# A second norm applied behind the gate and up products, operands split during the output projection, and attention units in another order

### What does this kernel compute?

```python
h = rmsnorm(x, norm_mix)                      # 1024 features
# token mixer: HGRN2 heads, and attention over compressed blocks, selected blocks and a window
merged = sigmoid(mg_a) * (o_hg @ W_a) + sigmoid(mg_b) * (o_nsa @ W_b)
x = x + merged @ w_out
h2 = rmsnorm(x, norm_ffn)                     # x * rsqrt(mean(x*x) + eps) * norm_ffn
g, u = split(h2 @ w_gate_up)                  # 2816 features each
conv = causal_depthwise_conv3(g) + conv_b     # three taps along the tokens; its last inputs are an output
x = x + (gelu(conv) * u) @ w_down
```

### What was edited?

The parts `h_high` and `h_low` are now those of `xT` times the gain, without the norm, and are made tile by tile while the output projection runs. `square_sums` stands behind the first gate tile. VectorE multiplies each gate and up product by `rs` as it leaves its bank; ScalarE, which emptied the gate banks before, now reads the copy in SBUF, and makes `act_high`. In attention, a value projection is moved ahead of the transposes of the recurrent keys, the scores of unit 3 go behind the values of unit 1, and gate projections and the values of unit 3 move with them.

```diff
 # bank plan
-        out += [(f"g{j}", "A"), (f"u{j}", "V")]
+        out += [(f"g{j}", "V"), (f"u{j}", "V")]
 # TensorE
+                hgrn_values(0, l)
                 pe.wait_ge(kl_ready, len(LEVELS) + 1)
                 for h in range(HH):
                     bank = begin(AXR, f"krt{h}")
...
-                hgrn_values(0, l)
                 bank = begin(AXR, "kcm")
...
                 turned(1)
+                out_gate(2, l)
+                values(1)
                 scores(3)
-                values(1)
-                out_gate(2, l)
+                out_gate(3, l)
                 turned(2)
-                out_gate(3, l)
+                merge_gate(0, 0, l)
                 values(2)
...
                         turned(3)
-                        merge_gate(0, 0, l)
-                        values(3)
                     for c in (2 * hb, 2 * hb + 1):
...
+                    if hb == 0:
+                        values(3)
...
-                square_sums()
-
                 for j in range(NJ):
                     u = FFU + j
                     pe.wait_ge(w_low, u + 1)
                     split_tile(MM, f"g{j}", u, 0, h_high, h_low, (h_lo, 1) if j == 0 else None)
+                    if j == 0:
+                        square_sums()
                     split_tile(MM, f"u{j}", u, 1, h_high, h_low)
 # ScalarE
                 for m in range(KD):
                     sc.wait_ge(x_ready, m + 1)
+                    A(h_high[:, m, :], xT[:, m, :], ACT.Copy, scale=prm[:, 8 + m:9 + m]).then_inc(*st.up(h_hi))
                     A(sq[:, m, :], xT[:, m, :], ACT.Square).then_inc(*st.up(squares_x))
...
+                split(FFU + 1)
                 norm(st, (AB("norm2"), AXR.filled("norm2")), False)
-                for k in range(KD):
-                    sc.wait_ge(h_ready, KD + k + 1)
-                    A(h_high[:, k, :], hT[:, k, :], ACT.Copy).then_inc(*st.up(h_hi))
-                split(FFU + 1)
                 for j in range(NJ):
...
-                    A(gx[:, 2:2 + SEQ], bank[:, 0:SEQ], ACT.Copy)
...
-                    A(cv, bank[:, 0:T], ACT.Identity, bias=prm[:, 17 + j:18 + j],
...
+                    A(cv[:, 0:SEQ], gx[:, 2:2 + SEQ], ACT.Identity, **taps)
...
                     A(cv, cv, ACT.Gelu_apprx_tanh).then_inc(*st.up(gelu_ready))
+                    sc.wait_ge(gated_up, j + 1)
+                    A(act_high[:, j, :], cv, ACT.Copy).then_inc(*st.up(act_hi))
 # VectorE
+                def h_rest(k):
+
+                    ve.wait_ge(h_hi, k + 2)
+                    V.scalar_tensor_tensor(h_low[:, k, :], xT[:, k, :], prm[:, 8 + k:9 + k],
+                                           h_high[:, k, :].bitcast(F32), ALU.mult, ALU.subtract).then_inc(*st.up(h_lo))
+
                 for m in range(KD):
                     bank = take(MM, f"wo{m}")
                     V.tensor_tensor(xT[:, m, :], xT[:, m, :], bank[:, 0:T], ALU.add).then_inc(*st.up(x_ready))
...
+                    if m:
+                        h_rest(m - 1)
...
+                h_rest(KD - 1)
+                split(FFU + 1)
                 ve.wait_ge(rs_ready, 2)
-                for k in range(KD + 2):
-                    if k < KD:
-                        V.scalar_tensor_tensor(hT[:, k, :], xT[:, k, :], prm[:, 8 + k:9 + k], rs[:, 0:T], ALU.mult,
-                                               ALU.mult).then_inc(*st.up(h_ready))
...
                 for j in range(NJ):
...
+                    bank = take(MM, f"g{j}")
+                    V.tensor_tensor(gx[:, 2:2 + SEQ], bank[:, 0:SEQ], rs[:, 0:SEQ], ALU.mult)
...
+                    if j:
+                        act_rest(j - 1)
                     if j:
                         split(FFU + j + 1)
...
+                    bank = take(MM, f"u{j}")
+                    V.tensor_tensor(ut, bank[:, 0:T], rs[:, 0:T], ALU.mult).then_inc(*st.up(mm_dve))
+                    ve.wait_ge(biased, j + 1)
                     for tap in (1, 0):
...
                     ve.wait_ge(gelu_ready, j + 1)
-                    bank = take(MM, f"u{j}")
-                    V.tensor_tensor(cv, cv, bank[:, 0:T], ALU.mult).then_inc(*st.up(mm_dve))
-                    ve.wait_ge(*st.settled())
-                    link(V.tensor_copy(act_high[:, j, :], cv))
...
+                    V.tensor_tensor(cv, cv, ut, ALU.mult).then_inc(*st.up(gated_up))
```

More of the change, by code:

```diff
@@ L135, in scored @@
         return [(f"sc{n}_{e}", "V") for e in range(4)]
-    out += scored(0) + scored(1) + turned(0) + scored(2) + [("ov0", "V")] + turned(1) + scored(3) + [("ov1", "V")]
+    out += scored(0) + scored(1) + turned(0) + scored(2) + [("ov0", "V")] + turned(1) + [("ov1", "V")] + scored(3)
     out += turned(2) + [("ov2", "V")]
@@ L140, in ax_plan @@
         out += [(f"skt{hb}_{x}", "AV"[x % 2]) for x in range(4)]
-        out += turned(3) + [("ov3", "V")] if hb == 0 else []
-        out += [(f"ds{c}", "V") for c in (2 * hb, 2 * hb + 1)]
+        out += turned(3) if hb == 0 else []
+        out += [(f"ds{c}", "V") for c in (2 * hb, 2 * hb + 1)] + ([("ov3", "V")] if hb == 0 else [])
         n = 4 + 2 * hb
@@ L344, in hybrid_step @@
         cvo = part(attb, 1320, DFF)
+        ut = part(attb, 4136, T)
         S1 = CHUNK
@@ L416, in hybrid_step @@
             lsem("merged_ready"), lsem("prefix_ready"), lsem("conv_ready"), lsem("gelu_ready"), lsem("act_ready"))
+        biased, gated_up, act_hi = lsem("conv_centre"), lsem("act_product"), lsem("act_high")
         glast_ready, cvo_ready, xin_in, y_ready = lsem("glast_ready"), lsem("cvo_ready"), lsem("x_in"), lsem("y_ready")
@@ L1332, in layer @@
                 A(ktn[:, 0, :], bank[:, 0:T], ACT.Copy).then_inc(*st.up(ax_act))
+                hgrn_values(0)
                 sc.wait_ge(ql_ready, len(LEVELS) + 1)
@@ L1337, in layer @@
                     A(krS[0:SMP, h, :], bank[0:SMP, 256:384], ACT.Copy).then_inc(*st.up(ax_act))
-                hgrn_values(0)
                 bank = take(AXR, "kcm")
@@ L1379, in layer @@
                 turned(1)
+                out_gate(2)
                 unit_exp(3)
-                out_gate(2)
+                out_gate(3)
                 turned(2)
-                out_gate(3)
+                merge_gate(0, 0)
                 for hb in range(2):
@@ L1390, in layer @@
                         turned(3)
-                        merge_gate(0, 0)
                     def sample_exp(n):
@@ L1487, in layer @@
                         split(FFU + j + 1)
-                    bank = take(MM, f"g{j}")
                     gx, cv = gext[j % 2], cvt[j % 2]
-                    if j == 0:
-                        sc.wait_ge(pre_ready, 1)
+                    sc.wait_ge(*MM.emptied_at(f"g{j}"))
                     if j >= 2:
-                        sc.wait_ge(conv_ready, j - 1)
-                        sc.wait_ge(pre_ready, j + 1)
                         sc.wait_ge(act_ready, j - 1)
-                    A(gx[:, 2:2 + SEQ], bank[:, 0:SEQ], ACT.Copy)
-                    A(gx[:, 2 + SEQ:GX].rearrange("p (b s) -> p b s", b=NSEQ)[:, :, 2:2 + STEPS],
-                      bank[:, SEQ:T].rearrange("p (b s) -> p b s", b=NSEQ), ACT.Copy)
-                    A(cv, bank[:, 0:T], ACT.Identity, bias=prm[:, 17 + j:18 + j],
-                      scale=prm[:, 39 + 2 * NJ + j:40 + 2 * NJ + j]).then_inc(*st.up(mm_act))
+                    taps = dict(bias=prm[:, 17 + j:18 + j], scale=prm[:, 39 + 2 * NJ + j:40 + 2 * NJ + j])
+                    A(cv[:, 0:SEQ], gx[:, 2:2 + SEQ], ACT.Identity, **taps)
+                    A(cv[:, SEQ:T].rearrange("p (b s) -> p b s", b=NSEQ),
+                      gx[:, 2 + SEQ:GX].rearrange("p (b s) -> p b s", b=NSEQ)[:, :, 2:2 + STEPS], ACT.Identity,
+                      **taps).then_inc(*st.up(biased))
                     sc.wait_ge(conv_ready, j + 1)
                     A(cv, cv, ACT.Gelu_apprx_tanh).then_inc(*st.up(gelu_ready))
+                    sc.wait_ge(gated_up, j + 1)
+                    A(act_high[:, j, :], cv, ACT.Copy).then_inc(*st.up(act_hi))
                 nc.scalar.preload_act_table_set("natural_log_exp_and_others")
@@ L1774, in layer @@
                 unit_scale(2)
+                out_gate(2)
+                unit_out(1)
                 unit_reduce(3)
-                unit_out(1)
-                out_gate(2)
+                out_gate(3)
                 unit_turned(2)
                 unit_scale(3)
-                out_gate(3)
                 unit_out(2)
@@ L1788, in layer @@
                         unit_turned(3)
-                        unit_out(3)
                     for c in (2 * hb, 2 * hb + 1):
@@ L1801, in layer @@
                         ve.sem_inc(*st.up(ax_dve))
+                    if hb == 0:
+                        unit_out(3)
                     def sample_reduce(n):
@@ L1948, in layer @@
                     ve.sem_inc(*st.up(mm_dve))
+                    if m:
+                        h_rest(m - 1)
                     if m in (1, 3, 5):
                         split(10 + m // 2)
```

(34 more changed lines are left out.)

### Where does the old version spend its time?

One profiled execution on the slowest core, in us unless ns is written; L12 is line 12 of the kernel. 1 busy time (PEld: TensorE's weight loads), 2 busy tenths in 40 slices (PEclk: granted clock), 3 DMA queues, 4 the chain that ended last, 5 costly groups with the idle time before them and its releaser, 6 DMA issues.

```text
span 1253.4 us, 20590 instructions
## 1 busy us (share of the span) xinstructions
PE 1196.4 (95%) x8397; PEld 1016.3 (81%) x8397; DVE 635.8 (51%) x1184; ACT 472.7 (38%) x800; POOL 154.9 (12%) x290
## 2 busy tenths in 40 slices
PE   5999998999999999999899999899999999999995
PEld 3775656678998999999867575567899899999994
DVE  3244244348557767654232524544575676765433
ACT  2130255354345444432122213644534545454220
POOL 0036100003120010100002440000311110100000
PEclk9999999999998999999989999999999899999998
DMA  7453251247744444334524353223594444532501
GB/s 258 135 170 133 68 166 36 59 141 199 248 135 135 135 135 159 120 110 133 172 61 143 102 188 111 68 68 102 144 297 140 135 135 143 172 123 85 192 1 42
DMA packets 136670, 166.01 MB, mean 132 GB/s; under 512 B 14613, under 2 KB 97335, under 8 KB 136247
## 3 DMA queue, kind: packets, MB, share of 16 engines
q1 hardware_dynamic: 136570, 164.64, 41.1%
HBM read 156.22 MB, written 12.46 MB: 135 GB/s over the span
## 4 chain that ended last, share of the span: by engine, by line
PE 91%; DVE 4%; ACT 2%; issue 1%; DMA 0%; SPq 0%; POOLq 0%; DVEq 0%; PEldq 0%; ACTq 0%
PE mm L637 64%; PE ax L637 23%; PE ax L640 4%; ACT attb L1237 1%; DVE ring_low L1854 1%; DMA attb<-in_norm_final 0%; DVE attb L1671 0%; ACT L1237 0%; ACT work L1237 0%; DVE hT L1555 0%; DVE attb L1688 0%; ACT work_parts L1237 0%; DVE xT L1999 0%; DVE mixb L2012 0%; DVE mixb L1889 0%
## 5 line engine op out<-in xcount | busy, mean ns | idle before, releaser
L1854 DVE TENSOR_TENSOR ring_low<-ring,work_parts 128x2048 fp32r<-128x2048 f32 (+1 forms) x96 | 207.2, 2158 | 143.1 <-ACT work_parts L1237 142.7
L637 PE MATMUL mm<-work_parts 128*128 128x320 f32 x832 | 259.2, 312 | 6.2 <-DVE h_low L1858 6.2
L637 PE MATMUL mm<-h_low,work_parts 128*128 128x320 f32 x832 | 261.0, 314 | 0.0
L637 PE MATMUL mm<-work_parts,ring_low 128*128 128x320 f32 x832 | 257.9, 310 | 0.0
L1237 ACT ACTIVATE work_parts<-ring 128x2048 fp32r<-128x2048 f32 (+1 forms) x96 | 173.8, 1810 | 159.6 <-PE mm L637 81.2
L637 PE MATMUL mm<-hT,ring 128*128 128x320 f32 (+1 forms) x896 | 215.0, 436 | 0.7 <-DVE hT L1555 0.7
L637 PEld LDWEIGHTS mm<-hT,ring 128*128 128x128 f32 (+1 forms) x896 | 145.2, 176 | 59.6 <-issue 4.1
L637 PEld LDWEIGHTS mm<-work_parts 128*128 128x128 f32 x832 | 157.7, 190 | 10.0 <-issue 9.2
L637 PEld LDWEIGHTS mm<-h_low,work_parts 128*128 128x128 f32 x832 | 158.3, 190 | 0.0
L637 PEld LDWEIGHTS mm<-work_parts,ring_low 128*128 128x128 f32 x832 | 158.3, 190 | 0.0
L637 PE MATMUL ax<-act_parts,work_parts 128*128 128x320 f32 x544 | 125.8, 310 | 2.3 <-DVE ring_low L1854 1.6
(11 more groups left out here) (211 smaller groups left out, 1408.5 us busy)
## 6 DMA issues: line engine op xcount, KB each, us to landing
ring<-in_w_gate_up SPq DMA_DIRECT2D x44, 1024.0 KB, 6.6
ring<-in_w_in SPq DMA_DIRECT2D x12, 2048.0 KB, 8.6
ring<-in_w_in SPq DMA_DIRECT2D x18, 1024.0 KB, 7.9
ring<-in_w_down SPq DMA_DIRECT2D x6, 1536.0 KB, 6.8
ring<-in_w_out SPq DMA_DIRECT2D x4, 2048.0 KB, 13.7
ring<-in_w_down SPq DMA_DIRECT2D x4, 2048.0 KB, 8.4
ring<-in_w_down SPq DMA_DIRECT2D x4, 1280.0 KB, 5.8
ring<-in_cache_cmp_kv SPq DMA_DIRECT2D x32, 128.0 KB
```

Of the source, the lines that this page charges most:

```text
L637: return nc.tensor.matmul(out, lhsT, rhs, start=start, stop=stop)
L1854: V.tensor_tensor(unit_of(u, ring_r), unit_of(u, ring), unit_high(u).bitcast(F32), ALU.subtract).then_inc(*st.up(w_low))
```

### What were the times without the change?

| | before |
|---|---|
| median of 3 runs | 1254.27 us |
| profiled execution, its own time | 1255.17 us |
| its span | 1253.4 us |
| TensorE (PE) busy | 1196.4 us, 95% |
| VectorE (DVE) busy | 635.8 us, 51% |
| ScalarE (ACT) busy | 472.7 us, 38% |
| GpSimd (POOL) busy | 154.9 us, 12% |
| mean granted TensorE clock | 0.983 |
| PE's share of the chain that ended last | 91% |

### Did it help?

Change in run time: +0.71%.

The changed kernel takes 1264.9 us (median of 7 runs, 1262.1 to 1267.33) against 1254.19 us before (median of 7 runs). The medians stand 10.7 us apart; the ratio estimated over all the runs is 1.0071, with a 95% interval from 1.0048 to 1.0094. So it is slower by 0.5 to 0.9%, where a gain of 17 us was forecast.

The account below looks back on a forecast made before the run. The prediction took TensorE, busy 95% of the span, to bound the kernel. About 13 us from the gap at the second norm plus 4 from attention made 17, so 1237 us, between 1229 and 1245.

Parts of the forecast that it names:

- The gap at the second norm: Before the first gate product: closing 3.1 us idle, the slow clock and half a microsecond gains 6.7 and 6.5 us, 13.2 together.
- the new work in the feed-forward stage costs nothing: Feed-forward stage: added VectorE multiplications are cheap, VectorE being busy about 70% behind a continuous TensorE; no cost in the sum.
- The way to slower that the prediction named: VectorE, emptying both banks, holds 44 gate tiles half a microsecond each: 22 us against 17, near 1259 us; no own chance.
- an outcome that was given 19%: Whole kernel: the time after the change lies within 1% of the time before, chance 0.19.
- Attention: Reordered attention: TensorE waits of 1.20 and 2.32 us around the fourth unit's scores get filled; 4 us gained in all.
- The forecast wait for ScalarE behind the late exponentials: Attention: the third unit's turned rows wait about 2 us for ScalarE, as the fourth unit's scores come later.
- The count of 2 us gained a layer: Attention's net gain from the new order, after the new ScalarE wait: 2 us a layer, 4 in all.

### Why was the prediction wrong?

- **The gap at the second norm was worth what was forecast.** The prediction took 13.2 us for both layers from it: an idle TensorE, and matmuls at a granted clock of 0.58 and 0.61 behind it. With the second norm changed, but the waits that the change brought into the loop and behind it removed by reordering, the stretch from the last branch products through the output projection into the down tiles takes 209.5 us a layer against 216.0 before: 6.58 and 6.42 us less, 13.0 in all. That kernel took 1241.3 us, 12.9 below the 1254.2 measured before. In the changed kernel itself the clock stays at 1.00 there.

- **The step that failed** is that the new work in the feed-forward stage costs nothing, argued from VectorE being busy only about 70% of it "behind a continuous TensorE". TensorE did not stay continuous. The multiplications by themselves were not what cost the time: kernels that keep all of them ran TensorE at full pace again. Put at nothing in the sum was the new order in which ScalarE and VectorE wait for each other, with the activation's high part moved to ScalarE. Busy time did not decide; a closed ring of waits did. The change made VectorE's product wait for gelu, ScalarE's high part of the activation wait for that product, and, as ScalarE works in order, the next weight tile's high part wait for both; VectorE in turn did that tile's low part (2.29 us) ahead of the up product and the taps. One turn of the ring took 7.45 us where TensorE has 7.04 us of work in a pair of tiles. In the same 108 us TensorE did 701 matmuls instead of 739, with VectorE busy 73%, and waited about once a pair for the low part of the weights.

- **This ring and its end are the main cause of the slower kernel.** With the same instructions on the same engines, and only ScalarE's weight part moved ahead of its wait for the product and VectorE's activation remainder moved behind the taps, the kernel took 1246.9 us instead of 1264.9, and TensorE did a pair in 7.04 us again. With the activation's high part given back to VectorE, which adds 15 us to VectorE's busy time, and the low part taken right behind it, it took 1242.4 us. More work on the engine that seemed overloaded made the kernel faster, so the amount of work was not the cause. With the order of attention alone put back, the changed kernel took 1269.3 us, so attention was not the cause either.

- **A second loss stood at the end of the loop and was not in the prediction.** The first down unit is 36 matmuls, about 5.3 us. The second unit's weights could be split only after the last gelu, product, high part and a table load of 1.28 us on ScalarE. TensorE waited 2.74 us and then ran at a granted clock of 0.79 over 8 us. With that split moved ahead of the last gelu as well, the wait went, the clock was 1.00, and the kernel took 1241.3 us. By the length of this stretch with and without each edit, the loop cost 15.5 us over both layers and the end 10.2: 25.7 us together. Less the 13.0 gained, that is the loss of 12.7 us that the traces before and after show in this stretch; their whole spans differ by 11.4. The division between loop and end is uncertain by about 1.3 us in the second layer: the 36 matmuls behind the wait took 8.28 us there in the kernel with only the loop's two steps moved, and 6.94 us in the changed kernel.

- **The way to slower that the prediction named was nearly the one that came.** It priced gate tiles held up by half a microsecond each behind VectorE waiting for ScalarE. Measured were 0.41 us a pair, but TensorE waited for the weights' low part and not for emptied banks, and the end of the loop came on top. Its price, about 1259 us, lies within 1% of the time before, an outcome that was given 19%; the way itself had no chance of its own. The rows to add up one turn were there: in the trace before, the weight parts alone take 1.92 and 2.29 us of each 7.04.

- **Attention was a minor term, and its size was not confirmed.** The forecast wait for ScalarE behind the late exponentials came, 2.34 us where about 2 was said. The count of 2 us gained a layer was too high for the profiled run: the stretch became 1.2 and 0.2 us shorter. What it left out: two new waits of under half a microsecond, among small matmuls, stood ahead of a value projection that then took 8.73 us where 7.03 was usual. Together that is 2.65 us a layer, and the projection was slow in every kernel with the new order and in none with the old. With the order of attention alone put back, the changed kernel took 4.4 us longer by the medians, in runs that spread over 9 us, so what the new order gives stays open.

### What carries over to other kernels?

When a change gives two in-order engines more work inside a loop that TensorE sets the pace of, add up one turn of their waits on each other, through every queue, and compare it with TensorE's time for one iteration; busy shares do not show it. If the turn is too long, look first for a step that stands in a queue behind a wait that it does not need: moving two such steps was worth 18 us here, without taking any work away. Then check the first iteration behind the loop, where the same queues have to deliver for another stage.

### What was not expected of the hardware?

With the two steps of the loop reordered and the second down unit's weights split ahead of the last gelu, GpSimd's copy of 128 x 2 elements took 2.28 us where it took 0.38 in the kernel after. VectorE's and GpSimd's instructions of that run in order of time:

```profile
432.46 2.29 DVE L1857 TENSOR_TENSOR ring_low<-ring,work_parts 128x2048 fp32r<-128x2048 f32 x1
432.53 2.28 POOL L2167 COPY work<-attb 128x2 f32<-128x2 f32 x1 [1.95 <-DVE attb L1978]
```

The copy starts 0.07 us behind VectorE's weight remainder and ends 0.06 us behind its end. In the kernel after it started ahead of that remainder (433.97 against 434.56) and was through in 0.38 us. GpSimd's busy time grew from 155.9 to 235.9 us, and no engine is seen to wait for this copy. The Trainium skill, page "SBUF — State Buffer", section "SBUF: two separate sides", says that a VectorE operation with two SBUF inputs and a GpSimd operation that reads SBUF exclude each other, the one that starts first holding the shared ports for its whole instruction; this trace agrees, with 2.28 us for a copy of two columns.

In the changed kernel the clock fell after short waits. Before the value projection of 8.73 us TensorE had waited only 0.47 and 0.48 us among small matmuls. The granted clock of the projection's window was 0.80, with 0.50, the lower of the two levels (1.2 GHz), from 158 to 160 us (TensorE's busy time, granted clock, DMA share, GB/s):

```profile
148.90:156.60 7.70, 6.74 (x63) 1.00 0.00 0
156.60:165.30 8.70, 8.70 (x20) 0.80 0.93 299
158.00:160.00 2.00, 2.00 (x4) 0.50 1.02 339
```

In the kernel before, the same small matmuls ran without a wait, and the projection behind them took 7.03 us. No run takes the two waits alone away, so that they brought the clock down is the nearest reading and is not shown.
